# One matmul over 128 output partitions becomes two over 64: the expert sum of a streaming encoder

**Profile.** One profiled execution on the slowest core, in us unless ns is written; L12 is line 12 of the kernel. 1 busy time (PEld: TensorE's weight loads), 2 busy tenths in 40 slices (PEclk: granted clock), 3 DMA queues, 4 the chain that ended last, 5 costly groups with the idle time before them and its releaser, 6 DMA issues.

```text
span 3988.5 us, 33505 instructions
## 1 busy us (share of the span) xinstructions
PE 3232.1 (81%) x9308; PEld 1563.7 (39%) x9308; DVE 2872.6 (72%) x5788; ACT 1199.1 (30%) x2325; POOL 2516.2 (63%) x2355
## 2 busy tenths in 40 slices
PE   7776789985978887888889778978788886868877
PEld 3443334442424433443444244434443442323333
DVE  2257988765787687769686877687768687687775
ACT  2441121242125313522452155215431342111211
POOL 0004677655677677677677767675667666567774
PEclk9988999997999999999999999989899998889998
DMA  5247999989999999999999999999999999899996
GB/s 198 90 150 270 338 368 371 380 311 398 359 383 405 370 389 378 380 363 385 364 386 362 386 354 350 358 384 340 323 363 387 365 386 409 311 361 372 390 387 224
DMA packets 456951, 1380.75 MB, mean 346 GB/s; under 512 B 49216, under 2 KB 119744, under 8 KB 455744
## 3 DMA queue, kind: packets, MB, share of 16 engines
q0 software_dynamic: 331776, 1208.11, 78.5%
q1 hardware_dynamic: 98784, 147.78, 10.5%
q10 hardware_dynamic: 26208, 22.72, 1.7%
HBM read 1350.11 MB, written 28.31 MB: 346 GB/s over the span
## 4 chain that ended last, share of the span: by engine, by line
PE 39%; DMA 15%; POOL 14%; DVE 13%; issue 11%; ACT 7%; SPq 1%; ACTq 0%; DVEq 0%; POOLq 0%
PE sum_ps L956 14%; POOL v_ring L768 7%; POOL u_ring L752 7%; DMA u_ring<-expert_u_in,idx_tile 7%; PE z_ps L899 6%; DMA v_ring<-expert_v_in,idx_tile 6%; PE z_ps L851 4%; DVE u_ring L2021 3%; PE z_ps L998 3%; PE sum_ps L851 2%; DVE acc L2035 2%; PE pair_ps L1028 2%; PE pair_ps L1016 2%; DMA qd<-qk_turned 1%; DVE arena L2118 1%
## 5 line engine op out<-in xcount | busy, mean ns | idle before, releaser
L956 PE MATMUL sum_ps<-v_ring,diag 128*128 128x512 f32 x3100 | 1605.6, 653 | 399.9 <-DMA v_ring<-expert_v_in,idx_tile 348.3
L752 POOL DMA_INDIRECT u_ring<-expert_u_in,idx_tile x1152 | 1254.2, 1089 | 792.3 <-DVE dots L2021 476.0
L2021 DVE CUSTOM_DVE_ANT_0 u_ring<-u_ring,z_ps 128x1024 f32<-128x1024 f32 x1072 | 1297.0, 1217 | 401.7 <-DMA u_ring<-expert_u_in,idx_tile 337.0
L768 POOL DMA_INDIRECT v_ring<-expert_v_in,idx_tile x1152 | 1222.2, 1061 | 354.2 <-issue 330.2
L956 PEld LDWEIGHTS sum_ps<-v_ring,diag 128*128 128x128 f32 x3100 | 593.8, 206 | 1163.8 <-DMA v_ring<-expert_v_in,idx_tile 584.9
L2035 DVE SCALAR_TENSOR_TENSOR acc<-v_ring,coef,acc 128x1024 f32<-128x1024 f32 x368 | 472.7, 1284 | 8.6 <-DMA v_ring<-expert_v_in,idx_tile 8.5
L1521 ACT ACTIVATE diag<-ident,coef 128x128 f32<-128x128 f32 x775 | 290.0, 397 | 620.6 <-PE sum_ps L956 565.6
L851 PE MATMUL z_ps<-weights,arena 128*128 128x512 f32 x672 | 308.2, 609 | 18.3 <-ACT arena L1533 10.1
L899 PE MATMUL z_ps<-weights,arena 128*128 128x512 f32 x672 | 298.0, 597 | 1.1 <-ACT arena L1466 1.1
L2286 DVE TENSOR_REDUCE neg_max<-z_ps 128x1 f32<-128x128 f32 (+6 forms) x112 | 89.8, 802 | 192.4 <-PE z_ps L1000 192.1
L1016 PE MATMUL pair_ps<-ident,arena 128*128 128x128 f32 x576 | 109.9, 305 | 112.6 <-ACT arena L1656 90.8
(11 more groups left out here) (261 smaller groups left out, 3319.2 us busy)
## 6 DMA issues: line engine op xcount, KB each, us to landing
u_ring<-expert_u_in,idx_tile POOLq DMA_INDIRECT x1152, 6.8
v_ring<-expert_v_in,idx_tile POOLq DMA_INDIRECT x1152, 6.8
weights<-w_in_in SPq DMA_DIRECT2D x6, 2048.0 KB, 18.2
u_ring<-w_query_in SPq DMA_DIRECT2D x16, 512.0 KB, 4.7
v_ring<-w_query_in SPq DMA_DIRECT2D x16, 512.0 KB, 7.7
weights<-w_out_in SPq DMA_DIRECT2D x2, 4096.0 KB, 24.1
weights<-w_query_in SPq DMA_DIRECT2D x1, 8192.0 KB, 54.3
qk_turned<-arena ACTq DMA_DIRECT2D x28, 256.0 KB, 7.4
```

Of the source, the lines that this page charges most:

```text
L752: pool.indirect_dma_start(u_rows[r % U_RING][:, :], None, ins["expert_u"], bass.IndirectOffsetOnAxis(ap=idx_tile[:, e % 2, at:at + 1], axis=0)
L768: pool.indirect_dma_start(v_rows[g % V_RING][:, :], None, ins["expert_v"], bass.IndirectOffsetOnAxis(ap=idx_tile[:, e % 2, at:at + 1], axis=0)
L956: mm = nc.tensor.matmul(sum_ps[:, half * W:(half + 1) * W], diag[:, by_tensor[g] % DIAGS, :], v_rows[g % V_RING][:, half * W:(half + 1) * ...
L2021: nc.vector.tensor_tensor_reduce(row, row, c, 1.0, 0.0, ALU.mult, ALU.add, dots[:, s % 2, r % TOP:r % TOP + 1]).then_inc(u_used, 1)
```

**Old kernel.**

| what | value |
|---|---|
| time, median of 2 runs | 3983.11 us (3978.77 to 3987.45) |
| span of the profiled execution | 3988.5 us |
| TensorE matmul (PE) busy | 3232.1 us, 81% |
| VectorE (DVE) busy | 2872.6 us, 72% |
| GpSimd (POOL) busy | 2516.2 us, 63% |
| ScalarE (ACT) busy | 1199.1 us, 30% |
| DMA queue of the gathers, share of 16 engines | 78.5% |
| chain that ended last | PE 39%, DMA 15%, POOL 14%, DVE 13%, issue 11%, ACT 7% |
| largest part of that chain | PE `sum_ps` L956, 14% |

**Task.**

```python
u = expert_u[idx]                                            # (t, 8, 16, 1024)
act = gelu(einsum('td,thkd->thk', c, u), approximate=False)
coef = (g * act).astype(c.dtype)
return einsum('thk,thkd->td', coef, expert_v[idx])           # the sum that the change touches
```

**Modification.** Each of the two matmuls of a row becomes two: one takes the first 64 columns of `diag` and writes output partitions 0 to 63, the other takes the last 64 and writes partitions 64 to 127. Both read the same 512 columns of the row of V over all its 128 partitions. The semaphore is still raised once, by the last matmul of the row.

```diff
                     for half in range(2):
-                        mm = nc.tensor.matmul(sum_ps[:, half * W:(half + 1) * W], diag[:, by_tensor[g] % DIAGS, :],
-                                              v_rows[g % V_RING][:, half * W:(half + 1) * W],
-                                              start=False, stop=(g % ROWS == ROWS - 1), skip_group_check=True)
+                        for side in range(2):
+                            own = slice(side * P // 2, (side + 1) * P // 2)
+                            mm = nc.tensor.matmul(sum_ps[own, half * W:(half + 1) * W],
+                                                  diag[:, by_tensor[g] % DIAGS, own],
+                                                  v_rows[g % V_RING][:, half * W:(half + 1) * W],
+                                                  start=False, stop=(g % ROWS == ROWS - 1), skip_group_check=True)
                     mm.then_inc(v_used, 1)
```

**Forecast.** The DMA was taken to set the pace, TensorE close behind; 0.75 us x 107 rows = 80 us makes 416 us of TensorE work in 400, stretching the middle 2400 us by some 8%, 200 us, to 4200 us, range 4030 to 4880.

**After the run.** The kernel now needs 1.5% more time.

| | before | after |
|---|---|---|
| time, median of 2 runs | 3983.11 us | 4050.25 us (4044.79 to 4055.71) |
| span of the profiled execution | 3988.5 us | 4053.9 us |
| TensorE matmul busy | 3232.1 us | 3321.9 us |
| chain that ended last: PE, POOL, DVE | 39%, 14%, 13% | 44%, 12%, 12% |

The ratio after to before is 1.0153, 95% interval 1.0128 to 1.0179: the kernel is 67 us slower, a clear loss, though a third of what was forecast.

The account below looks back on a forecast made before the run.

Parts of the forecast that it names:

- a price for going in and out of the split: On TensorE, at each row: entering and leaving the 64-wide matmuls was claimed to cost some 0.3 us per row.
- one unpaired 0.43 us instruction per row: In a row's eight matmuls: only neighbours overlap, leaving about one instruction without a partner, 0.43 us more per row.
- the price per row: On TensorE in the 1600 to 2000 us window: 0.75 us more for each of 107 rows, 80 us.
- The last step of the sum: From 416 us of TensorE work in 400, the middle 2400 us were said to stretch by some 8%, 200 us.
- one average for the whole middle: The 1600 to 2000 us window, TensorE busy 336 of 400 us and DMA 98%, stood for the middle 2400 us.
- the prediction's own case of full overlap: Sides overlap fully, across halves too, and the DMA keeps the pace: about 3990 us; within 2% had chance 0.11.
- the two terms that were too large: Per row on TensorE: 0.43 us for an unpaired instruction and some 0.3 us for going in and out.

**Why the prediction was right in its direction and wrong in its size.**

**The main cause.** The kernel became 1.53% slower because TensorE pays about 0.35 us each time it goes from 128-wide work into a stretch of 64-wide rows and out again. A row is the eight instructions (four before) that add one gathered row of V, and a stretch is a run of rows with no other TensorE work between them; there are 410. That makes some 140 us by estimate, of which about half reaches the end: the part that falls where TensorE never waits. It is the border that costs, not the split: with four matmuls per row over 128 partitions and 256 columns, as many instructions and no border, the ratio was 0.9992 (0.9981 to 1.0004); with one plain matmul of 0.32 us put at the same 410 places and everything 128 wide, it was 1.0130 (1.0113 to 1.0147), near the change's 1.0153. The change itself was timed in two executions; with its two loops exchanged the ratio was 1.0138 (1.0118 to 1.0159).

**Right: slower, and a price for going in and out of the split.** The prediction put "some 0.3 us" on it, with no row behind the figure; the timeline has 0.10 us before a stretch, 0.15 in it and 0.10 behind it. The Trainium skill, page "TensorEngine Tiling (Array Packing)", section "Key Properties", says that changing the tiling mode drains the engine and that tiles run in parallel. The trace agrees with both: at a border the next weights load no earlier than their matmul, where they led it by 0.11 us before, and eight instructions of 512 columns take 1.87 us where four took 1.72 us.

**Wrong: one unpaired 0.43 us instruction per row.** The prediction let a side's second instruction wait in line, so that only neighbours overlap. There is no unpaired one: the second of two rows in a stretch costs 1.72 us, as before. With all of side 0 issued ahead of side 1 a row still took 1.88 us. That term was 0.43 of the 0.75 us that the prediction added per row, and it measured zero.

**Wrong: the price per row.** It was charged to 107 rows in 400 us. It is paid per stretch, and in the whole kernel there are 410 stretches of 775 rows. The sum for TensorE should have been 410 x 0.35 = 140 us, not 775 x 0.75 = 580 us. The last step of the sum was wrong as well: 416 us of work in 400 is 4%, some 100 us in the middle 2400 us, and not the 8% and 200 us that the forecast of 4200 us rests on.

**Wrong: one average for the whole middle.** The prediction asked whether the work of TensorE passes 400 us in 400, so that it takes over from the DMA. It came to 337.2 us in the same 400 us window and 335.7 of 396 us in a whole stage. By that rule a cost of 0.35 us a stretch would have hidden, and the kernel would have stayed near 3990 us, as in the prediction's own case of full overlap. So the direction came out right partly by luck: the two terms that were too large stood in for a path that the prediction did not have. The window joins parts with different limits. In one part of a middle stage TensorE was busy 69.9 of 71 us before; the same work took 74.5 us after, with 73.4 us busy, and the DMA share fell from 0.95 to 0.91. There TensorE set the pace already, and the other engines wait for it: VectorE's wait for attention scores rose from 192 to 211 us in all, and GpSimd's wait for VectorE to free the buffers of U from 476 to 536 us. In the run with the plain extra matmul these waits were 214 and 524 us, and in the run with 256 columns, which lost nothing, 195 and 492.5 us.

**Where the other half went.** Between the starts of neighbouring stretches TensorE waits in neither trace in 228 of 409 intervals. These are longer after by 0.345 us in the median, 72 us in all: there the price passes on nearly whole. In the 181 others TensorE waits, for gathers above all, and takes the cost out of its waits; they are 9 us shorter in all. A stretch of 33 rows took 95 us before and after. With 307 changes of width put into the longest stretches alone (5 rows and more) the ratio was 1.0015 (0.9999 to 1.0031); with the split in all other stretches alone it was 1.0127 (1.0086 to 1.0168). For the same reason a kernel with the split in the first 512 columns of every row alone, 775 changes of width in all, took 4066 us and not the 4080 to 4150 us expected of it: 307 of its changes stand in those longest stretches.

**What to carry to other kernels.**

Splitting a matmul of full width over output partitions gained nothing on TensorE here, because the two halves side by side take as long as the whole; it added a price at each border between widths. Count the borders in the order of issue, not the instructions. A unit that is 84% busy on average can be full in one place and wait in the next: a delay added where it never waits reaches the end, one added where it waits for a transfer does not. So divide a window by what the unit waits for before comparing its sum with the time that passed.

**What was not expected of the hardware.**

Two float32 matmuls over different 64 output partitions, reading the same 128 partitions of 512 columns, ran fully side by side: 16 instructions in 3.58 us, 0.45 us a pair, against 0.43 us for one 128-wide instruction. The order of issue within a row made no difference (1.87 and 1.88 us). And the same columns in twice as many matmul instructions (6200 instead of 3100), with twice the 128-wide weight loads (1233 us of loads instead of 594), cost the kernel nothing: ratio 0.9992.
